# The first two modulation groups in buffers of their own, with the tables on another queue

## The edit

The 16 slices of the first two groups get a buffer and a semaphore each (four in `mod_raw`, twelve in `mod_early`), and SyncE asks for them without waiting: group 0, then x, weight unit 0, six slices of group 1, weight unit 1, and the last two. The tables are asked for by ScalarE in the order 3, 4, 0, 1, 2, of which 3 and 4 hold the conditioning vectors, and `cond` waits for these two alone. TensorE takes group 0 ahead of the turn of x, and group 1 behind it.

```diff
--- before.py
+++ after.py
@@ -116,6 +116,7 @@
         with ExitStack() as region:
             x_rows = sb("x_rows", [P, NT, D], F32, region)
             table = sb("table", [P, 5, P], F32, region)
+            mod_early = sb("mod_early", [P, MOD_FIRST * KC - 4, D], F32, region)
 
         with ExitStack() as region:
 
@@ -224,6 +225,7 @@
         w_lo_ready = sem("w_lo_ready")
         unit_used = sem("unit_used")
         mod_in = [sem(f"mod_in{n}") for n in range(4)]
+        mod_early_in = [sem(f"mod_early_in{n}") for n in range(MOD_FIRST * KC)]
         mod_used = sem("mod_used")
         mod_copied = sem("mod_copied")
         mod_turned = sem("mod_turned")
@@ -400,6 +402,11 @@
         mod_glu = range(mod_in_chunk[1], mod_conv_chunk)
         mod_conv = range(mod_conv_chunk, mod_conv_chunk + MOD_IN_CONV_NORM)
         BEFORE_NORM = 4
+        TABLES = (3, 4, 0, 1, 2)
+
+        def early_raw(n):
+            return mod_raw[:, n] if n < 4 else mod_early[:, n - 4]
+
 
         def in_slices(q):
 
@@ -413,10 +420,9 @@
                     sp.wait_ge(w_lo_ready, u - RING + 1)
                 sp.dma_start(w_raw[:, slot, 0:chunks], src).then_inc(w_in[slot], 16)
 
-            def load_mod(g0, i, k, first=False):
-
-                if not first:
-                    sp.wait_ge(mod_used, KC * i + (KC * g0 + k - 3))
+            def load_mod(g0, i, k):
+
+                sp.wait_ge(mod_used, KC * i + (KC * g0 + k - 3))
                 src = w_mod[g0 // 9, k * P:(k + 1) * P, ds(i * D + g0 % 9 * D, D)]
                 sp.dma_start(mod_raw[:, k % 4], src).then_inc(mod_in[k % 4], 16)
 
@@ -445,25 +451,19 @@
             def load_glu_slice(m):
                 load_mod(mod_glu[0], m // KC, m % KC)
 
-            for t in range(5):
-                if t < NT:
-                    sp.dma_start(x_rows[:, t, :], x_src[t]).then_inc(x_in[t], 16)
-                else:
-                    ffn_in_units(0, 0, first=True, which=range(t - NT, t - NT + 1))
-                sp.wait_ge(consts, 6)
-                rows = {0: ((b_mod[0].rearrange("(r p) -> r p", p=P), 0, 72), (ln_g.rearrange("l j (r p) -> (l j r) p", p=P), 72, 120)),
-                        1: ((b_mod[1].rearrange("(r p) -> r p", p=P), 0, 72), (ln_b.rearrange("l j (r p) -> (l j r) p", p=P), 72, 120)),
-                        2: ((cv_dw[0].rearrange("t (r p) -> (t r) p", p=P)[0:P], 0, P),),
-                        3: ((cv_dw[0].rearrange("t (r p) -> (t r) p", p=P)[P:TAPS * KC], 0, TAPS * KC - P), (c[0].rearrange("(r p) -> r p", p=P), 120, 128)),
-                        4: ((dn_conv[0].rearrange("t (r p) -> (t r) p", p=P), 0, 72), (cv_b1[0].rearrange("(r p) -> r p", p=P), 72, 88),
-                            (cv_dwb[0].rearrange("(r p) -> r p", p=P), 88, 96), (cv_ln_g[0].rearrange("(r p) -> r p", p=P), 96, 104),
-                            (cv_ln_b[0].rearrange("(r p) -> r p", p=P), 104, 112), (cv_b2[0].rearrange("(r p) -> r p", p=P), 112, 120),
-                            (c_ctx.rearrange("(r p) -> r p", p=P), 120, 128))}[t]
-                for src, a, b in rows:
-                    sp.dma_start(table[a:b, t, :], src).then_inc(table_in[t], 16)
-            for g in range(MOD_FIRST):
-                for k in range(KC):
-                    load_mod(g, 0, k, first=(g == 0 and k < 4))
+            def load_early(g, slices):
+                for k in slices:
+                    n = KC * g + k
+                    src = w_mod[0, k * P:(k + 1) * P, g * D:(g + 1) * D]
+                    sp.dma_start(early_raw(n), src).then_inc(mod_early_in[n], 16)
+
+            load_early(0, range(KC))
+            for t in range(NT):
+                sp.dma_start(x_rows[:, t, :], x_src[t]).then_inc(x_in[t], 16)
+            ffn_in_units(0, 0, first=True, which=range(0, 1))
+            load_early(1, range(0, 6))
+            ffn_in_units(0, 0, first=True, which=range(1, 2))
+            load_early(1, range(6, KC))
             ffn_in_units(0, 0, first=True, which=range(2, 4))
             for s in range(stages):
                 u0 = UNIT0[s]
@@ -846,7 +846,20 @@
                     if u < LAST_UNIT:
                         upper_w(u, o % RING, u // RING + 1)
 
-            act.wait_ge(table_out, 5)
+            rows = {0: ((b_mod[0].rearrange("(r p) -> r p", p=P), 0, 72), (ln_g.rearrange("l j (r p) -> (l j r) p", p=P), 72, 120)),
+                    1: ((b_mod[1].rearrange("(r p) -> r p", p=P), 0, 72), (ln_b.rearrange("l j (r p) -> (l j r) p", p=P), 72, 120)),
+                    2: ((cv_dw[0].rearrange("t (r p) -> (t r) p", p=P)[0:P], 0, P),),
+                    3: ((c[0].rearrange("(r p) -> r p", p=P), 120, 128), (cv_dw[0].rearrange("t (r p) -> (t r) p", p=P)[P:TAPS * KC], 0, TAPS * KC - P)),
+                    4: ((c_ctx.rearrange("(r p) -> r p", p=P), 120, 128), (dn_conv[0].rearrange("t (r p) -> (t r) p", p=P), 0, 72),
+                        (cv_b1[0].rearrange("(r p) -> r p", p=P), 72, 88), (cv_dwb[0].rearrange("(r p) -> r p", p=P), 88, 96),
+                        (cv_ln_g[0].rearrange("(r p) -> r p", p=P), 96, 104), (cv_ln_b[0].rearrange("(r p) -> r p", p=P), 104, 112),
+                        (cv_b2[0].rearrange("(r p) -> r p", p=P), 112, 120))}
+            for t in TABLES:
+                if t == 0:
+                    act.wait_ge(consts, 4)
+                for src, a, b in rows[t]:
+                    act.dma_start(table[a:b, t, :], src).then_inc(table_in[t], 16)
+            act.wait_ge(table_out, 2)
             act.activation(cond[:, :, 0], params[:, COL_CCTX:COL_CCTX + KC], ACT.Silu).then_inc(cond_ready, 1)
             act.activation(cond[:, :, 1], params[:, COL_C:COL_C + KC], ACT.Silu).then_inc(cond_ready, 1)
             for j in range(2):
@@ -1323,17 +1336,19 @@
 
             for n, started in enumerate((act_ready, r_ready, glu_ready)):
                 dve.memset(begun[:, n:n + 1], 0.0).then_inc(started, 1)
-            for t in range(5):
-                dve.wait_ge(turned, t + 1)
-                dve.tensor_copy(params[:, t * P:(t + 1) * P], bank[t % 4][:, 0:P]).then_inc(table_out, 1)
+            for n, t in enumerate(TABLES):
+                dve.wait_ge(turned, n + 1)
+                dve.tensor_copy(params[:, t * P:(t + 1) * P], bank[n % 4][:, 0:P]).then_inc(table_out, 1)
+            dve.wait_ge(table_out, 3)
+            copy_mod(0, 0)
+            store_mod(0, 0)
             for o in range(KC):
                 dve.wait_ge(turned, 5 + o + 1)
                 dve.tensor_copy(x[:, o], bank[o % 2][:, 0:T]).then_inc(x_ready, 1)
             for j in range(2):
                 lower_w(j, j)
-            for g in range(MOD_FIRST):
-                copy_mod(g, 0)
-                store_mod(g, 0)
+            copy_mod(1, 0)
+            store_mod(1, 0)
             scale_of(0)
             dve.wait_ge(small, 1)
             for o in range(KC):
@@ -1511,10 +1526,20 @@
                     same = [g for g in range(g0 + i) if half_of[g] == half]
                     if same:
                         pe.wait_ge(mod_copied, same[-1] + 1)
-                pe.wait_ge(mod_in[k % 4], i * 32 + (32 * g0 + 16 * (k // 4 + 1)))
+                pe.wait_ge(mod_in[k % 4], i * 32 + (32 * (g0 - MOD_FIRST) + 16 * (k // 4 + 1)))
                 for j in range(4):
                     mm = pe.matmul(mod_ps[half][MOD_COLS * j:MOD_COLS * (j + 1), :], cond[:, k, :], mod_raw[:, k % 4, MW * j:MW * (j + 1)],
                                    start=(k == 0), stop=(k == KC - 1))
+                mm.then_inc(mod_used, 1)
+
+            def early_slice(g, k):
+
+                if g and k == 0:
+                    pe.wait_ge(mod_copied, g)
+                pe.wait_ge(mod_early_in[KC * g + k], 16)
+                for j in range(4):
+                    mm = pe.matmul(mod_ps[0][MOD_COLS * j:MOD_COLS * (j + 1), :], cond[:, k, :],
+                                   early_raw(KC * g + k)[:, MW * j:MW * (j + 1)], start=(k == 0), stop=(k == KC - 1))
                 mm.then_inc(mod_used, 1)
 
             def turn_mod(g0, i, stored=0):
@@ -1761,12 +1786,16 @@
 
             pe.wait_ge(consts, 6)
             loads = (2, 2, 1, 2, 7)
-            for t in range(5):
+            for n, t in enumerate(TABLES):
                 pe.wait_ge(table_in[t], 16 * loads[t])
-                if t == 4:
+                if n == 4:
                     pe.wait_ge(table_out, 1)
-                pe.transpose(bank[t % 4][:, 0:P], table[:, t, :], ident[:, :]).then_inc(turned, 1)
+                pe.transpose(bank[n % 4][:, 0:P], table[:, t, :], ident[:, :]).then_inc(turned, 1)
+            pe.wait_ge(cond_ready, 2)
+            for k in range(KC):
+                early_slice(0, k)
             pe.wait_ge(table_out, 5)
+            turn_mod(0, 0)
             for t in range(NT):
                 pe.wait_ge(x_in[t], 16)
             for o in range(KC):
@@ -1775,11 +1804,9 @@
                 for t in range(NT):
```

(8 more changed lines are left out.)

## The computation

```python
def adaln_params(cond, w_mod_l, b_mod_l):
    m = jax.nn.silu(cond) @ w_mod_l + b_mod_l      # (1024) @ (1024, 9 * 1024)
    return m.reshape(cond.shape[0], 1, N_MOD, D_MODEL)

def modulate(x, m, slot):
    return x * (1.0 + m[:, :, 3 * slot + 1]) + m[:, :, 3 * slot]

def swiglu_ffn(h, w_in, w_out):
    a = h @ w_in
    return (jax.nn.silu(a[..., D_FF:]) * a[..., :D_FF]) @ w_out

def run_trunk(x, cond, ...):
    for l in range(DEPTH):
        m = adaln_params(cond, w_mod[l], b_mod[l])
        y = swiglu_ffn(modulate(x, m, 0), ffn_w_in[l, 0], ffn_w_out[l, 0])
        x = layer_norm(DEEPNORM_ALPHA * x + 0.5 * m[:, :, 2] * y, ln_g[l, 0], ln_b[l, 0])
        ...
```

## Baseline

| what | value |
|---|---|
| time, median of 3 | 1944.98 us (1944.9 to 1945.53) |
| the profiled execution, its own time | 1943.46 us |
| its span in the profile | 1941.6 us |
| TensorE (PE) busy | 1819.6 us, 94% |
| VectorE (DVE) busy | 1033.0 us, 53% |
| ScalarE (ACT) busy | 773.4 us, 40% |
| GpSimd (POOL) busy | 297.6 us, 15% |
| moved by DMA | 254.12 MB, mean 131 GB/s |
| chain that ended last | PE 78%, DVE 12%, DMA 3% |

### Profiler output for the unedited kernel

The page is one execution under the profiler, slowest core; times in us unless marked ns, Lnnn a source line. Parts: engine busy times, 40 slices in busy tenths (PEclk is TensorE's granted clock), DMA queues, the critical chain, the costliest instruction groups (busy, mean ns, idle before and its releaser), DMA issues.

```text
span 1941.6 us, 30386 instructions
## 1 busy us (share of the span) xinstructions
PE 1819.6 (94%) x11079; PEld 1666.5 (86%) x11079; DVE 1033.0 (53%) x1740; ACT 773.4 (40%) x1198; POOL 297.6 (15%) x357
## 2 busy tenths in 40 slices
PE   4999999887899999999999998999889998999998
PEld 1889999676578999997999997968788866999997
DVE  1533444799864344446444447765655547444444
ACT  0333332555544344325444325544344434444422
POOL 0200000565422000003000004000122223000001
PEclk7999999998899999999999999999899989999999
DMA  7764445655357444446444454422000024344441
GB/s 265 229 213 146 121 134 165 223 179 163 109 185 249 122 122 122 139 146 217 130 128 120 131 162 124 129 65 66 17 13 11 11 90 130 109 130 130 131 124 38
DMA packets 369960, 254.12 MB, mean 131 GB/s; under 512 B 9715, under 2 KB 350307, under 8 KB 369891
## 3 DMA queue, kind: packets, MB, share of 16 engines
q1 hardware_dynamic: 369891, 253.21, 42.8%
HBM read 250.55 MB, written 2.62 MB: 130 GB/s over the span
## 4 chain that ended last, share of the span: by engine, by line
PE 78%; DVE 12%; issue 3%; DMA 3%; ACT 2%; SPq 1%; POOL 0%; DVEq 0%; ACTq 0%; POOLq 0%
PE bank L1453 23%; PE bank L1455 22%; PE bank L1454 22%; PE bank L1516 3%; DMA mod_raw<-in_w_mod 2%; DVE conv L1046 2%; DVE tap_odd L1046 2%; DVE w_lo L950 1%; PE bank L1714 1%; DVE h_full L996 1%; PE bank L1682 1%; PE bank L1691 1%; PE bank L1558 1%; PE bank L1729 1%; PE bank L1648 1%
## 5 line engine op out<-in xcount | busy, mean ns | idle before, releaser
L1453 PE MATMUL bank<-h_hi,w_hi 128*128 128x384 f32 x1920 | 656.4, 342 | 10.2 <-POOL h_lo L587 9.7
L1454 PE MATMUL bank<-h_lo,w_hi 128*128 128x384 f32 x1920 | 645.5, 336 | 0.0
L1455 PE MATMUL bank<-h_hi,w_lo 128*128 128x384 f32 x1920 | 645.4, 336 | 0.0
L950 DVE TENSOR_TENSOR w_lo<-w_raw,w_hi 128x1024 fp32r<-128x1024 f32 x336 | 430.9, 1305 | 185.3 <-ACT w_hi L713 183.3
L713 ACT ACTIVATE w_hi<-w_raw 128x1024 fp32r<-128x1024 f32 x336 | 344.2, 1050 | 294.0 <-PE bank L1455 293.9
L1453 PEld LDWEIGHTS bank<-h_hi,w_hi 128*128 128x128 f32 x1920 | 363.0, 189 | 45.1 <-issue 27.2
L1454 PEld LDWEIGHTS bank<-h_lo,w_hi 128*128 128x128 f32 x1920 | 363.2, 189 | 0.1
L1455 PEld LDWEIGHTS bank<-h_hi,w_lo 128*128 128x128 f32 x1920 | 362.9, 189 | 0.0
L1455 PE MATMUL bank<-act_hi,w_lo 128*128 128x384 f32 x704 | 235.9, 335 | 0.0
L1454 PE MATMUL bank<-act_lo,w_hi 128*128 128x384 f32 x704 | 235.8, 335 | 0.0
L1453 PE MATMUL bank<-act_hi,w_hi 128*128 128x384 f32 x704 | 235.8, 335 | 0.0
(11 more groups left out here) (299 smaller groups left out, 1806.5 us busy)
## 6 DMA issues: line engine op xcount, KB each, us to landing
w_raw<-in_ffn_w_in SPq DMA_DIRECT2D x176, 512.0 KB, 4.7
mod_raw<-in_w_mod SPq DMA_DIRECT2D x144, 512.0 KB, 5.2
w_raw<-in_ffn_w_out SPq DMA_DIRECT2D x64, 448.0 KB, 3.5
w_raw<-in_ffn_w_out SPq DMA_DIRECT2D x32, 512.0 KB, 3.7
w_raw<-in_dn_w_in SPq DMA_DIRECT2D x32, 512.0 KB, 3.9
w_raw<-in_cv_w SPq DMA_DIRECT2D x24, 512.0 KB, 4.3
w_raw<-in_dn_w_out SPq DMA_DIRECT2D x8, 512.0 KB, 4.0
out<-x_rows SPq DMA_DIRECT2D x6, 256.0 KB, 2.1
```

Source lines behind the costliest of these rows:

```text
L950: dve.tensor_tensor(w_lo[:, slot], w_raw[:, slot], w_hi[:, slot].bitcast(F32), ALU.subtract).then_inc(w_lo_ready, 1)
L1453: pe.matmul(ps, w_hi[:, w_slot, k], a_hi, start=start, stop=False)
L1454: pe.matmul(ps, w_hi[:, w_slot, k], a_lo, start=False, stop=False)
L1455: return pe.matmul(ps, w_lo[:, w_slot, k], a_hi, start=False, stop=stop)
```

## Timing with the edit

The kernel needs nearly the same time, 0.49% less.

The changed kernel took 1933.86 us, median of 7 executions (1931.0 to 1936.26), against 1944.9 us of the kernel before beside it (7 executions, 1938.15 to 1946.6). The ratio is 0.9951, 95% interval 0.994 to 0.9963: faster, by about half a per cent. The medians differ by 11.0 us, the ratio amounts to 9.5 us, and its interval to 7.2 to 11.7 us. In a second session, on another chip, it took 1930.94 us against 1941.83 us, ratio 0.9941, interval 0.9923 to 0.9959.

A forecast was written before the change was run, and what follows sets the result against it. The head was taken as bound by sixteen 512 KB modulation slices; an 11.3 MB stream ending at 34.6 to 36.6 us plus 5.3 us starts the product at 40 to 42 us, 11 us earlier: 1934 us, range 1929 to 1938.

The forecast's parts named there:

- The head becomes one unbroken stream: Head, before the first product: with a buffer each, slices are asked for from the start, replacing waits of 6.35, 6.71, 6.40 us.
- The size of the stream: Head: 11.3 MB ahead of the last slice, 32.1 to 34.1 us, last slice there at 34.6 to 36.6 us, not 46.02.
- What follows the last slice stays 5.3 us: Between last slice and first product: the 5.3 us stay, the product starting on the halved clock as before.
- The start of the product: End of the head: first projection's product starts at 40 to 42 us, 9.5 to 11.5 us earlier, taken as 11.
- Tables, the turn of x (its transposition by TensorE) and group 0 (the first eight slices) hide under the stream: Head: this work is short and hidden; TensorE consumes a slice in about 1.1 us, one arrives each 1.5 us.
- The feared delay of the tables: Head: late tables make cond, group 0 and x follow the stream, adding some 13 us, about 1947 us; slower given 0.02.
- Nothing behind gives it back: Behind the first product: the head's gain, taken as 11 us, is kept, as weight transfers move forward with it.

## Afterwards

### Why the prediction was right

**The main cause.** The head, which is all that runs ahead of the first product, was limited by how many modulation slices (pieces of 512 KB of the modulation weights) were in flight, and by when they were asked for. With a buffer for each of the sixteen slices, and nothing else changed, the first product started at 43.52 us in place of 51.36 and the kernel took 1933.69 us against 1941.34 (ratio 0.9957, 0.9946 to 0.9968). With the whole change, but a slice asked for only once the fourth before it was used, it started at 47.03 us in place of 39.28, with a ratio of 0.9993 (0.9977 to 1.0009). With only the tables (rows of small parameters) moved to ScalarE's queue it started at 48.22 us, with a ratio of 0.9991 (0.9974 to 1.0007). Alone the two parts give 7.84 + 3.14 = 10.98 us of earlier start, together 12.08. With the buffers alone the tables stand in front of the slices, which are asked for from 14.11 us, and the first 10 us moved 190 GB/s; with the change they are asked for from 0.81 us, and the first 10 us moved 295. In time, the buffers alone already gave as much as the whole change (1933.69 and 1933.86 us); that the 4.24 us by which the rest moves the start make the kernel faster is not shown. One queue with the slices ahead of the tables was not run.

**The head becomes one unbroken stream: right.** It was predicted that three waits for slices become one stream whose end sets the first product. The chain after the change has one wait for slices, 9.06 us, in place of three that summed to 19.46, and the last slice is used from 33.94 us in place of 46.02.

**The size of the stream: a little too long.** 11.3 MB ahead of the last slice, at 331 to 352 GB/s from 2.5 us, was to put the last slice at 34.6 to 36.6 us; it was used from 33.94. The term that was mis-sized is the rate: it was taken from a stretch with four slices in flight (331 GB/s at a share of 0.94) and scaled by the share. With more in flight the same slices moved at 402 GB/s over 22 us (with the sixteen buffers alone), and the mixed stream of the change at 378 to 387, 374 from 2 to 34 us. That is 12.0 MB and not 11.3: further transfers, asked for from 25.50 us on, moved beside the last slices. At 374 GB/s from 2.5 us on, the 11.3 MB alone would have put the last slice near 32.7 us (an estimate), so two errors partly cancelled. Dividing the rate by the busy share did not find the real ceiling. The HBM Reference of the Trainium skill, under Specifications (TRN2), puts a core that streams alone at about 425 GB/s and each of two at about 358; the 402 GB/s of this one core are above the second and come near the first.

**What follows the last slice stays 5.3 us: right.** 39.28 - 33.94 = 5.34 us, as before. The product starts on the halved clock (1.2 GHz) again, as forecast: its instructions take 0.52 us until about 42 us, then 0.33.

**The start of the product: missed by 0.7 us, to the good side.** Forecast 40 to 42 us, measured 39.28, and 39.22 in a second profile; the term that was off is the rate. The gain of 9.5 to 11.5 us, taken as 11, was 12.08 us between the first pair of profiles and 10.2 between the second, where the head of the kernel before was 1.9 us shorter.

**Tables, the turn of x (its transposition by TensorE) and group 0 (the first eight slices) hide under the stream: right.** With x asked for and turned ahead of group 0 the product started at 39.39 us and the kernel took 1932.49 us. The order in which TensorE takes group 0 and x brings nothing by itself.

**The feared delay of the tables came in part and was hidden.** It was feared that the tables, sharing the DMA engines with the large slices, would come so late that `cond` (the conditioning vectors, which every slice is multiplied with), group 0 and x queue up behind the stream. `cond` was ready at 10.9 us, 5.7 us earlier than before. But the last table was turned only by 15.47 us, against 11.57 us in the kernel that held back all but four slices, and TensorE could take group 0 only behind it, at 15.40 us. The last slice was used at 33.94 us, so this was hidden. The Trainium skill's page DMA: Bandwidth & Descriptors, under Issuing engines are not separate DMA queues, says that a second issuing engine saves only issue time; the trace of the kernel in which only the tables were moved agrees: the slices were asked for 10.00 us sooner (3.77 in place of 13.77 us), while the three waits for them stay at 5.96 to 6.37 us.

**Nothing behind gives it back: about right in the medians, wrong in the first pair of profiles.** The medians fell by 1944.9 - 1933.86 = 11.0 us, and by 10.9 us in the second session; the ratios amount to 9.5 and 11.5 us. So most of the head's gain reaches the end. Yet the first pair of profiles kept 12.4 us up to the DeltaNet stage and 7.4 us behind it. Of the 5.1 us in between, 4.0 went in the scan loop over eight heads, where three of seven periods took 24.3 to 24.5 us in place of 23.06, each with a fall of TensorE's clock. A second profile of the changed kernel had two long periods, and each of the four kernels of the experiments had one to three. The third head was long in all six, while two profiles of the kernel before had no long period. Whether a changed head brings the clock's fall there, or whether it is chance, stays open.

**The closeness of the number is in part luck.** 1934 us was forecast and 1933.86 came, but in the first pair of profiles the head gained 1.1 us more than the 11 us taken, and part was lost in the scan loop. The kernel before itself spread from 1936.88 to 1945.8 us over the 27 executions beside the experiments; their median is 1941.34 us, from which the change is 7.5 us away and not 11.

### What to carry to other kernels

Where the first product waits for weights, count the transfers in flight before the bytes: at the start of a kernel memory that later holds activations is free, and a buffer for each early transfer makes a stream of what was a chain of waits. Ask for the large transfers without waiting for uses, and leave the order of hidden work alone. Moving the many small ones to another queue started the product 4.24 us earlier still, but brought no shorter time that these executions resolve. The rate of such a stream is not to be scaled up from a stretch with few transfers in flight.

### What the runs showed of the hardware

- Four slices of 512 KB in flight, each asked for after a use, gave 328 GB/s from 24 to 46 us, with 22.1 us of waits for uses in the queue; sixteen asked for without such waits gave 402 GB/s from 16 to 38 us.
- Issue itself can hold a queue. In the kernel after, six issues that wait for no semaphore took 10.60 us from 7.01 us on, while the first four had taken 1.88 us. The DMA share read 1.06 and 1.04 from 10 to 30 us, so transfers went on meanwhile; whether it delayed the last slice was not tested.
- Between two profiles, of two sessions on two chips, the head held by a chain of use and request differed (first product at 51.36 and 49.43 us); with the deep queue it did not (39.28 and 39.22).
- The clock of TensorE can fall or hold in the same stretch of the same instructions. In the scan loop it held 1.00 throughout in both profiles of the kernel before. In six profiles of changed kernels it fell in one to three of seven periods; in the one looked at closely it fell from 1.00 to 0.50 between 1 and 2 us into the head, with TensorE busy. Most long periods cost 1.2 to 1.5 us, two of them 3.9 us.
